# Half of the second embedding product moved to the recurrent entry, and weight splits moved ahead of the gate entries

### What does this kernel compute?

```python
for i in range(2):                                  # second_block
    h = rmsnorm(x, g_pre[i])
    u, z = split(h @ w_in[i])                       # 2048 -> 2 x 4096
    if i == 0: y = pool_mixer(u, ...)               # trailing means, grouped map
    else:      y = rglru(causal_depthwise_conv(u, ...), ...)   # recurrence over positions
    o = (y * silu(z)) @ w_out[i]                    # 4096 -> 2048
    x = x + rmsnorm(o, g_post[i])
    gate = sigmoid(rmsnorm(x, g_ple_in[i]) @ w_ple_gate[i])    # 2048 -> 2048
    e = p[i] @ w_ple[i]                             # 256 -> 2048: the embedding product
    x = x + rmsnorm(e * gate, g_ple_out[i])
```

### What does the change do?

The first half of layer 1's embedding product (chunk `C_X`) is computed at the recurrent entry, where the filler matmuls stood, with the sums of squares in its midst; its result goes from PSUM to SBUF (`ET`), from there to DRAM, and comes back to `EE` during layer 1's gate. The other half stays ahead of layer 1's gate. p of layer 1 is loaded and split during layer 0's gate. The last chunks ahead of each gate entry (two chunks) are split into A's place, free between A's last use and its next; so the three usual slots hold gate chunks earlier, and fewer splits stand between the pieces of x. Layer 1's gate entry has seven pieces instead of six. The gate entries take four tiles for each piece of A, and the table load for R stands ahead of the last projection tile.

```diff
@@ -52,16 +52,19 @@
 C_O = [C_L[0] + 80]
 C_E = [C_O[0] + 32]
 C_G = [C_E[0] + 2]
-C_L.append(C_G[0] + 16)
+C_X = C_G[0] + 16
+C_L.append(C_X + 1)
 C_O.append(C_L[1] + 72)
 C_E.append(C_O[1] + 32)
-C_G.append(C_E[1] + 2)
+C_G.append(C_E[1] + 1)
+C_EX = [[C_E[0], C_E[0] + 1], [C_X, C_E[1]]]
 NCH = C_G[1] + 16
 
 LEAD = [4, 7]
 O_END = [[C_O[l] + (LEAD[l] + i if i < LEAD[l] else 2 * i + 1) for i in range(16)] for l in range(2)]
 
-EXTRA = {C_E[0] + 1: 3, C_E[1] + 1: 3, C_WO + 3: 2, C_L[0] + 1: 0, C_G[0] + 1: 0, C_G[0] + 2: 1, C_L[1] + 1: 0, C_L[1] + 3: 1, C_G[1] + 1: 0, C_G[1] + 2: 1}
+EXTRA = {C_WO + 3: 2, C_L[0] + 1: 0, C_E[0]: 4, C_E[0] + 1: 3, C_G[0] + 2: 0, C_G[0] + 3: 1, C_G[0] + 15: 5,
+         C_L[1] + 1: 0, C_L[1] + 3: 1, C_E[1] - 1: 4, C_E[1]: 3, C_G[1] + 3: 0, C_G[1] + 4: 1}
 C_DOWN = [C_D0, C_D1]
 C_UP = [C_U0, C_U1]
 
@@ -231,9 +234,19 @@
         WX.append((both[:, 0, :], both[:, 1, :]))
     WX.append((WX_HIGH[:, :], WX_LOW[:, :]))
 
-    place["at"] = 640 + 16384 + 64 + 16384 + 64
-    both = put("WXA", [128, 2, 2048], FR)
-    WX.append((both[:, 0, :], both[:, 1, :]))
+    for x in (1, 0):
+        place["at"] = 640 + 16384 + 64 + 16384 * x + 64
+        both = put(f"WXA{x}", [128, 2, 2048], FR)
+        WX.append((both[:, 0, :], both[:, 1, :]))
+
+    place["at"] = base + 4096 + 2048 + 16384 + 64
+    EX_HIGH = put("EX_HIGH", [128, 2048], FR)
+    place["at"] = late + 64
+    EX_LOW = put("EX_LOW", [128, 2048], FR)
+    WX.append((EX_HIGH[:, :], EX_LOW[:, :]))
+
+    place["at"] = base + 4096 + 2048 + 16384 + 64
+    ET = put("ET", [128, 8, T])
 
     place["at"] = base
     UQ = put("UQ", [128, 2, 4 + T])
...
@@ -292,13 +306,14 @@
             order += [d["pool_w"][4 * g + 2 * hf + i] for i in range(2)]
     for l in range(2):
         if l == 1:
+            order += [d["w_ple"][2]]
             for g in range(8):
                 order += [w2[64 + 4 * g + i] for i in range(4)]
                 order += [w2[96 + 4 * g + i] for i in range(4)]
                 order += [d["lru_w"][g]]
         order += [d["w_out_2"][32 * l + 2 * i + c] for c in range(2) for i in range(LEAD[l])]
         order += [d["w_out_2"][32 * l + i] for i in range(2 * LEAD[l], 32)]
-        order += [d["w_ple"][2 * l + i] for i in range(2)]
+        order += [d["w_ple"][2 * l + i] for i in range(l, 2)]
         order += [d["w_gate"][16 * l + i] for i in range(16)]
     assert len(order) == NCH, (len(order), NCH)
 
...
@@ -410,25 +431,26 @@
 
     r_last = {1: (s_ev, EV[C_WO - 1]), 2: (s_ev, EV[C_D1 + 55]), 3: (s_ev, EV[C_L[0] + 77]),
               4: (s_om, 6), 5: (s_ev, EV[C_G[0] + 15]), 6: (s_em, 6), 7: (s_ev, EV[C_L[1] + 70]),
-              8: (s_om, 12), 9: (s_ev, EV[C_G[1] + 15])}
-
-    a_free = {1: C_WO, 2: C_U1, 3: C_O[0], 4: C_L[1], 5: C_O[1]}
-
-    PIECES = {"gate": [(0, 2), (2, 4), (4, 6), (6, 8), (8, 12), (12, 16)],
+              8: (s_om, 13), 9: (s_ev, EV[C_G[1] + 15])}
+
+    a_free = {1: C_WO, 2: C_U1, 3: C_E[0] + 1, 4: C_X, 5: C_E[1]}
+
+    PIECES = {"gate0": [(0, 2), (2, 4), (4, 6), (6, 8), (8, 12), (12, 16)],
+              "gate1": [(0, 1), (1, 2), (2, 4), (4, 6), (6, 8), (8, 12), (12, 16)],
               "lru": [(0, 1), (1, 2), (2, 4), (4, 8), (8, 12), (12, 16)],
               "last": [(8, 12), (12, 14), (14, 16)]}
 
     LAST_SCALE = [(0, 2), (2, 4), (4, 8)]
     LAST_BANKS = [bank[C_G[1] + i] for i in range(9, 13)]
 
-    UPD = {("gate", 0): 0, ("lru", 0): 6, ("gate", 1): 12, ("last", 1): 18}
+    UPD = {("gate", 0): 0, ("lru", 0): 6, ("gate", 1): 12, ("last", 1): 19}
 
 
     ENDS = [(12, 16, (i,)) for i in range(4)]
     POOL_ENTRY = [(0, 14, (0, 1)), (14, 16, (0,)), (14, 16, (1,)), (0, 16, (2,)), (0, 8, (3,)), "sums", (8, 16, (3,)),
                   (0, 16, (4,))]
-    GATE_ENTRY = [(0, 4, (0,)), (0, 4, (1,)), (4, 8, (0, 1)), (0, 8, (2,)), (8, 12, (0, 1, 2)), (0, 12, (3,))] + ENDS + [
-        (0, 5, (4,)), "sums", (5, 16, (4,))]
+    GATE_ENTRY = [steps + ENDS + [(0, 5, (4,)), "sums", (5, 16, (4,))] for steps in (
+        [(0, 4, (0, 1, 2)), (0, 4, (3,)), (4, 12, (0, 1, 2, 3))], [(0, 12, (0, 1, 2, 3))])]
     LRU_ENTRY = [(0, 12, (0, 1, 2, 3))] + ENDS + [(0, 2, (4,)), "sums", (2, 16, (4,))]
 
 
@@ -506,7 +528,8 @@
 
     POOL_LEAD = (5, 6, 6, 7, 7, 8)
 
-    GATE_LEAD = {i: i + 3 + (i > 12) for i in range(4, 15)}
+    GATE_LEAD = [{i: i + 3 for i in range(4, 15)} for l in range(2)]
+    GATE_LEAD[0].update({11: 15, 12: 16, 13: 18, 14: 19})
     s_silu = sem("silu_made")
 
     RECUR_END = [(0,), (1,), (2, 3), (4,), (5, 6), (7, 8)]
@@ -559,9 +582,16 @@
                 e.wait_ge(s_used, C_L[0])
                 e.dma_start(INV[:, :, :], d["c_inv"].rearrange("p (g t) -> p g t", g=4)).then_inc(s_const["inv"], 16)
                 e.dma_start(PT[:, :, :], p2[:, 0]).then_inc(s_pt[0], 16)
-            if c == C_L[1] + 4:
+            if c == C_G[0] + 6:
                 e.wait_ge(s_pl, 1)
                 e.dma_start(PT[:, :, :], p2[:, 1]).then_inc(s_pt[1], 16)
+            if c == C_L[1] + 8:
+                e.wait_ge(s_eva, EVA[1, 0, 3])
+                e.dma_start(e_away[:, :], ET[:, :, :].rearrange("p k t -> p (k t)")).then_inc(s_eaway, 16)
+            if c == C_G[1] + 5:
+                e.wait_ge(s_eaway, 16)
+                e.wait_ge(s_used, C_E[1])
+                e.dma_start(EE[:, 0:8, :].rearrange("p k t -> p (k t)"), e_away[:, :]).then_inc(s_eback, 16)
         o4 = out.rearrange("p (k t) -> p k t", k=KD)
         for q in range(4):
             if q == 3:
@@ -606,12 +636,6 @@
                 settle(e, bank[c], False)
             yield b
 
-    def keep_warm(e, b, n):
-
-        for _ in range(n):
-            e.matmul(BANK[b][:, T:T + 128], ONES_H[:, 0:128], ONES_H[:, 128:256], start=False, stop=True,
-                     skip_group_check=True)
-
     def summed(e, m):
 
         if m == 0:
@@ -622,13 +646,11 @@
             e.wait_ge(s_eva, EVA[m // 4 - 1, 1, 3])
         if m == 2:
             e.wait_ge(s_ev, EV["up", 1, [up_bank(1, q) for q in range(8)].index(4)])
-        if m == 5:
-            keep_warm(e, 4, 16)
+        if m == 6:
+            e.wait_ge(s_eva, EVA[1, 0, 3])
         e.wait_ge(s_acc, acc1[m])
         if m % 2:
             e.matmul(BANK[4][:, 0:T], ONES[:, :], ACC[:, :], start=True, stop=False)
-            if m == 5:
-                keep_warm(e, 4, 7)
             e.wait_ge(s_sq, 16 * m + 16)
             e.matmul(BANK[4][:, 0:T], ONES[:, :], SQ[:, 1, :], start=False, stop=True)
             settle(e, 4).then_inc(s_sum, 1)
@@ -984,36 +1006,40 @@
                     ins = block(e, psum(("o", l, i)), c, b, Y, 16 * hf + b, hf == b == 0, hf == 1 and b == 15)
                 ins.then_inc(s_used, 1)
 
+    def ple_half(e, l, x, m, sums):
+
+        c = C_EX[l][x]
+        e.wait_ge(s_lo, c + 1)
+        e.wait_ge(s_pl, 1 + l + l * x)
+        for o in range(8):
+            if o % 2 == 0:
+                if bank["e", l, x, o // 2] == 4:
+                    e.wait_ge(s_r, 2 * m + 1)
+                wait_bank(e, ("e", l, x, o // 2))
+            for k in range(2):
+                ins = block(e, BANK[bank["e", l, x, o // 2]][:, (o % 2) * T:(o % 2) * T + T], c, o * 2 + k, P, k,
+                            k == 0 and o % 2 == 0, k == 1)
+            if sums and o == 2:
+                summed(e, m)
+        ins.then_inc(s_used, 1)
+
     def pe_ple(e, l):
-        for x in range(2):
-            c = C_E[l] + x
-            e.wait_ge(s_lo, c + 1)
-            if x == 0:
-                e.wait_ge(s_pl, l + 1)
-            for o in range(8):
-                if o % 2 == 0:
-                    if x == 1 and o == 6:
-                        e.wait_ge(s_r, 2 * (3 + 4 * l) + 1)
-                    wait_bank(e, ("e", l, x, o // 2))
-                for k in range(2):
-                    ins = block(e, BANK[bank["e", l, x, o // 2]][:, (o % 2) * T:(o % 2) * T + T], c, o * 2 + k, P, k,
-                                k == 0 and o % 2 == 0, k == 1)
-                if x == 0 and o == 2:
-                    summed(e, 3 + 4 * l)
-            ins.then_inc(s_used, 1)
+        if l == 0:
+            ple_half(e, 0, 0, 3, True)
+            ple_half(e, 0, 1, 3, False)
+        else:
+            ple_half(e, 1, 1, 7, True)
 
     def pe_gate(e, l):
         c0, m = C_G[l], 5 + 4 * l
-        entering(e, m - 1, 3 + 2 * l, c0, GATE_ENTRY)
+        entering(e, m - 1, 3 + 2 * l, c0, GATE_ENTRY[l])
         for c in range(c0 + 5, c0 + 16):
             for _ in tile(e, c, A):
                 pass
         if l:
             pe_last(e, m)
         else:
-            summed(e, m)
-            wait_bank(e, C_L[1])
-            keep_warm(e, bank[C_L[1]], 50)
+            ple_half(e, 1, 0, 5, True)
 
     def pe_last(e, m):
 
@@ -1082,11 +1108,14 @@
             e.wait_ge(GL.sem, GL.at(("lo", 3)))
         if c == C_L[0] + 1:
             e.wait_ge(s_cl, n_coef[1, 23])
-        for l in range(2):
-            if c == C_E[l] + 1:
-                e.wait_ge(s_used, C_O[l])
```

(163 more changed lines are left out.)

### Where does the old version spend its time?

The page is one execution under the profiler, slowest core; times in us unless marked ns, Lnnn a source line. Parts: engine busy times, 40 slices in busy tenths (PEclk is TensorE's granted clock), DMA queues, the critical chain, the costliest instruction groups (busy, mean ns, idle before and its releaser), DMA issues.

```text
span 3370.8 us, 66680 instructions
## 1 busy us (share of the span) xinstructions
PE 3351.8 (99%) x29430; PEld 3324.4 (99%) x29430; DVE 2278.6 (68%) x2989; ACT 1636.2 (49%) x1794; POOL 165.4 (5%) x164
## 2 busy tenths in 40 slices
PE   9999999999999999999999999999999999999999
PEld 9999999999999999999999999999999999999998
DVE  6777679887655555545555587778646777787466
ACT  5555444454444343444444453333445667777455
POOL 0000000374300000000000000000000000000000
PEclk9999999999999999999999999999999999999999
DMA  7435465566666666655666545555554545555543
GB/s 258 158 141 181 175 225 181 195 226 233 232 236 219 219 219 219 214 199 189 209 214 214 202 178 203 196 190 186 201 199 176 191 169 197 198 188 188 211 178 138
DMA packets 125328, 669.45 MB, mean 199 GB/s; under 512 B 11056, under 2 KB 44592, under 8 KB 47344
## 3 DMA queue, kind: packets, MB, share of 16 engines
q1 hardware_dynamic: 88224, 623.44, 51.8%
q10 hardware_dynamic: 36816, 41.75, 3.9%
HBM read 643.39 MB, written 20.97 MB: 197 GB/s over the span
## 4 chain that ended last, share of the span: by engine, by line
PE 91%; DVE 6%; issue 1%; ACT 1%; DMA 0%; ACTq 0%; SPq 0%; DVEq 0%
PE PS L581 30%; PE PS L582 29%; PE PS L583 29%; DVE WL L1613 2%; ACT WH L1090 1%; DVE A L1640 1%; PE PS L892 0%; PE PS L893 0%; DVE WX L1613 0%; PE PS L781 0%; PE PS L766 0%; PE PS L872 0%; DVE OO L2180 0%; DVE XT L2186 0%; DVE TMP L1807 0%
## 5 line engine op out<-in xcount | busy, mean ns | idle before, releaser
L1613 DVE TENSOR_TENSOR WL<-RAW,WH 128x2048 fp32r<-128x2048 f32 x576 | 1318.4, 2290 | 815.4 <-ACT WH L1090 815.0
L581 PE MATMUL PS<-A,WH 128*128 128x256 f32 x5536 | 1550.0, 280 | 6.6 <-DVE A L1640 2.8
L583 PE MATMUL PS<-A,WL 128*128 128x256 f32 x5536 | 1534.2, 277 | 0.0
L582 PE MATMUL PS<-A,WH 128*128 128x256 f32 x5536 | 1534.2, 277 | 0.0
L1090 ACT ACTIVATE WH<-RAW 128x2048 fp32r<-128x2048 f32 x576 | 1102.1, 1914 | 836.4 <-PE PS L583 823.2
L581 PEld LDWEIGHTS PS<-A,WH 128*128 128x128 f32 x5536 | 1042.4, 188 | 12.6 <-issue 3.7
L582 PEld LDWEIGHTS PS<-A,WH 128*128 128x128 f32 x5536 | 1040.5, 188 | 0.5
L583 PEld LDWEIGHTS PS<-A,WL 128*128 128x128 f32 x5536 | 1040.1, 188 | 0.0
L581 PE MATMUL PS<-CO,WH 128*128 128x256 f32 x2048 | 566.4, 277 | 0.0
L582 PE MATMUL PS<-CO,WH 128*128 128x256 f32 x2048 | 566.4, 277 | 0.0
L583 PE MATMUL PS<-CO,WL 128*128 128x256 f32 x2048 | 566.4, 277 | 0.0
(11 more groups left out here) (317 smaller groups left out, 2897.1 us busy)
## 6 DMA issues: line engine op xcount, KB each, us to landing
RAW<-in_w_in SPq DMA_DIRECT2D x175, 1024.0 KB, 4.8
RAW<-in_peer_down SPq DMA_DIRECT2D x128, 1024.0 KB, 4.8
RAW<-in_peer_up SPq DMA_DIRECT2D x128, 1024.0 KB, 5.3
RAW<-in_w_out SPq DMA_DIRECT2D x80, 1024.0 KB, 4.8
RAW<-in_w_gate SPq DMA_DIRECT2D x32, 1024.0 KB, 4.8
RAW<-in_w_query SPq DMA_DIRECT2D x16, 1024.0 KB, 4.8
gates_away<-XT ACTq DMA_DIRECT2D x16, 1024.0 KB, 4.8
RAW<-in_pool_w SPq DMA_DIRECT2D x16, 1024.0 KB, 4.8
```

Source lines behind the costliest of these rows:

```text
L581: e.matmul(ps, wh, x[:, k, 0, :], start=first, stop=False, skip_group_check=True)
L582: e.matmul(ps, wh, x[:, k, 1, :], start=False, stop=False, skip_group_check=True)
L583: return e.matmul(ps, wl, x[:, k, 0, :], start=False, stop=last, skip_group_check=True)
L1613: e.tensor_tensor(W_LOW[c], RAW[:, c % NRAW, :], W_HIGH[c].bitcast(F32), ALU.subtract).then_inc(s_lo, 1)
```

### How long did it take before?

| | before |
|---|---|
| median of 3 runs | 3372.81 us |
| profiled execution | 3372.12 us, span 3370.8 us |
| PE busy | 3351.8 us (99%), granted clock 1.0 |
| VectorE busy | 2278.6 us (68%) |
| ScalarE busy | 1636.2 us (49%) |
| DMA | mean 199 GB/s |
| VectorE splits a weight chunk (L1613) | 576 times, 2290 ns each |
| ScalarE rounds a weight chunk (L1090) | 576 times, 1914 ns each |
| chain that ended last | PE 91%, VectorE 6%, issue 1%, ScalarE 1% |

### What was predicted before the run?

The prediction took TensorE to bound the kernel, with waits for VectorE left at three entries. Its terms, -5.4 + 0.2 - 1.9 - 1.5 = -8.6 us, less 0.7 us kept back, gave 3372.8 - 7.9 = 3364.9 us, range 3361 to 3369.5 us.

### Faster or slower?

The kernel needs nearly the same time, 0.29% less.

The changed kernel takes 3360.98 us (median of 9 runs, 3359.99 to 3366.21) against 3372.4 us (9 runs, 3369.6 to 3373.52): a ratio of 0.9971, 95% interval 0.9962 to 0.9979, so faster by 0.3%.

What follows compares the result with a forecast made beforehand.

Steps and rivals of the forecast that it cites:

- 5.4 us of work leave the stretch ahead of the second gate: Ahead of layer 1's gate: half an embedding product, 48 matmuls at 0.112 us, moves away, -5.4 us.
- cost only 0.2 us at the recurrent entry: Recurrent entry: 6.5 us of work in a 6.0 us hole, about 0.5 us later, about 0.3 back: +0.2 us.
- took back 1.9 us at the first and 1.5 us at the second: Gate entries: the first loses its whole wait, -1.9 us; the second keeps some 0.4 us, -1.5 us.
- The mis-sized term: First gate entry: TensorE's idle time of 1.12 + 0.77 us was expected to go, -1.9 us.
- 1 us and 0.4 us were forecast: Second gate entry: one split ends about 1 us after R is ready, so some 0.4 us of wait stay.
- a demand of one piece per 1.35 us with a supply of one per 1.15 us: Gate entries: four tiles want a piece of A every 1.35 us; VectorE needs about 1.15 us for one.
- keeping 0.7 us back for waits that could not be seen: Whole kernel: 0.7 us held back from the -8.6 us sum for unseen waits, leaving -7.9 us.
- The way to a slower kernel: Recurrent entry: one more VectorE split stalls TensorE by over 8 us, ending at about 3375 us; slower: 0.05.
- The trip through DRAM: Half the product, parked in DRAM, should be off the path, back about 20 us before its first use.
- the -8.6 us that the steps added up to: Whole kernel: -5.4 + 0.2 - 1.9 - 1.5 = -8.6 us, before the 0.7 us kept back.

### Why was the prediction right, and where it was off?

The forecast was 3364.9 us, faster, with a range of 3361 to 3369.5 us. The kernel took 3360.98 us: the direction and the main mechanisms were right. The gain, 11.4 us between the two medians, was nearly half larger than the 7.9 us forecast, and the time lies at the very edge of the range, 0.02 us below its lower end. Part of that depends on the set of executions: the unchanged kernel's median was 3372.4 us in the 9 compared here, and 3371.3 and 3370.2 us in 30 and 14 later ones.

**Main cause: half of the embedding product now runs in a hole, and TensorE no longer waits at the gate entries.** With the gate entries changed alone, product in its old place, the two gates were 5.1 us shorter; the product moved as well, with what goes with it, added 4.2 us to that. The forecast was that 5.4 us of work leave the stretch ahead of the second gate and cost only 0.2 us at the recurrent entry. Measured in the traces: layer 1's product and gate are 7.0 us shorter, 5.4 us of it the moved work, and the recurrent entry is 0.3 us longer. That the place is a hole was shown by leaving 40 of the 48 matmuls out there: the first matmul on A came only 0.4 us earlier, and TensorE stood still for 2.15 us. (That kernel took 3362.8 us as against 3361.0, but 2.3 us of its trace are a longer interval between matmuls that is told below, so the time by itself decides nothing.) In its trace the granted clock fell to 0.50 during that wait, for some 7 us. The chain from the last gate tile through the squares, their sum, R and the first piece of x sets the start of that entry, not TensorE.

**The gate entries: right in kind, too small for layer 0.** The forecast counted the idle time that the trace showed at each entry, 1.9 us, and took back 1.9 us at the first and 1.5 us at the second. Layer 0's gate came out 2.6 us shorter: the 20 us there held 156 matmuls before and 179 after, and 23 x 0.113 is 2.6 us. The mis-sized term is the wait. The trace gives a gap as idle only from the modelled end of the last matmul. A wait shown as 0.84 us put 1.11 us between two starts that are else 0.11 us apart, and the next start came 0.22 us later in place of 0.11: 1.1 us were lost. At the second gate the two effects of less cover and fewer waits netted out as forecast, at 6.96 - 5.44 = 1.5 us: with the gate entries changed alone, product in its old place, that gate gained 2.6 us, and with the product moved as well it gained 1.0 us less than 2.6 + 5.4. There half as much work covers the chain from the sums to the first piece: VectorE comes out of a split and takes up R 0.95 us after R is ready, and TensorE waits 0.50 us; 1 us and 0.4 us were forecast.

**Four tiles at a time are needed at the second gate; at the first they matter little.** The forecast compared a demand of one piece per 1.35 us with a supply of one per 1.15 us. With the old order of tiles put back, and all else as changed, the kernel took 3365.9 us. At the second gate it lost 3.6 us: TensorE waited 0.50, 0.72 and 1.04 us in a row, and its granted clock then fell to 0.50, the lower level of 1.2 GHz, for about 3 us. At the first gate it lost 1.2 us, but waited only 0.2 us; 0.8 us were the longer interval between matmuls that is told next. The earlier splits were never run without the new order, so what they bring alone is not shown.

**The step that failed: keeping 0.7 us back for waits that could not be seen.** What had not been seen went the other way: 0.7 us at the first gate, as said, and 2.3 us in the recurrent stage. In the profiled execution before, TensorE started a matmul every 0.1178 us instead of every 0.1133 us from 2729 to 2791 us, with full busy time and full clock; after the change it did not, which is 2.3 us. This is not a wait for data: the kernel before with one 32-column matmul added at 2735 us ran the same tiles, behind the same 0.84 us wait, at 0.1133 us, and its 10 times lay within 1.8 us (3369.2 to 3371.0) where 30 of the kernel before spread over 5.5 us (3369.2 to 3374.7). But it ran at 0.1133 us already ahead of the added matmul, so that matmul did not end anything there, and the two medians, 3370.2 and 3371.3 us, cannot be told apart. What sets the longer interval off stays open. It came in two executions of the unchanged kernel at the same place, and also in the changed kernel with the product left out. It did not come at this place in the changed kernel or with the gate entries changed alone, although the latter has the same 0.84 us wait ahead of that stretch. The changed kernel has it for 18 us elsewhere, in the recurrent entry, where a wait for a weight behind it took up the 0.7 us. So 2.3 of the 11.1 us that the two traces differ by come from TensorE's interval and not from the work that was moved; that the change takes the interval away is not shown. Whether executions without a profile have it each time cannot be seen. The fairest pair are the two kernels with that small matmul added to both, since neither has the longer interval in this stretch: 3370.2 and 3361.7 us, 8.5 us apart (in separate sets of executions), and 9.3 us between their spans.

**The rest.** The way to a slower kernel, late squares and late weights from one split more before the recurrent entry, did not come. The forecast had VectorE busy for 17 of the 20 us ahead of that entry; the trace before shows 15.8 us, from 2660 to 2680 us. The split of that chunk cost the entry nothing that shows, and the one wait left there is 0.45 us. The trip through DRAM is off the path: the load was issued at 3250.2 us and took 8.5 us, and the first use is at 3286.0 us, 27 us after its landing, where some 20 us were forecast.

The sum in short: +0.5 (before the touched part) - 2.6 + 0.3 - 2.3 - 7.0 = -11.1 us between the two spans. Without the first and the fourth term, which no step of the forecast spoke of, it is -9.3 us against the -8.6 us that the steps added up to: 0.7 us more at the first gate, the rest within 0.1 us.

### What carries over to other kernels?

Filler work that keeps TensorE busy marks a hole of known length: look for real work that needs nothing from the chain around it, even if its result then has to be parked in DRAM. At an entry compare how fast pieces are used up with how fast they are made, and widen the tile group until the user is slower than the maker; waits that follow one on another can cost the clock as well. Before a difference of a few us is put down to the work that was moved, count matmuls per stretch in the parts that the change did not touch. Size TensorE's losses by counting matmuls per stretch, not by busy or idle time.

### What did the runs show of the hardware?

- The interval between matmuls of 256 columns has two values at a granted clock of 1.0: 0.1133 us and 0.1178 us, both for tens of microseconds. In the kernel before, the longer one lasted from 2729 to 2791 us and ended at a small matmul of 32 columns; what starts it is open. The Trainium skill, "TensorE: Matmul & The Clock Gate", section Back-to-back issue gap, gives N / 2.4 + 2.5 ns for an isolated warm matmul, by estimate 109 ns at N = 256, and says that in a stream of weight loads and matmuls both set the spacing. Both intervals here, in such a stream, lie above 109 ns.
- The granted clock fell to 0.50 within a wait of 2.15 us that followed waits of 0.66 and 0.27 us (product left out), and after waits of 0.50, 0.72 and 1.04 us, which ended at 3257.7, 3259.0 and 3260.7 us (old order of tiles). It stayed at 1.0 after one wait of 0.5 us at the same entry in the changed kernel. With neither the fillers nor most of the product in the hole the clock fell, and with either it did not.
- 1 MB from SBUF to DRAM took 9.5 us from issue to landing and 8.5 us back, beside the weight stream, whose 1 MB loads took 4.8 us in the median.
